# Stick-breaking prompt units: one of the last four panel steps before the third tail instead of two

## The edit

Of the last four steps of each unit's second panel, two stood before the third tail and two behind it. Now one stands before it and three behind it. The amount of work is unchanged, and nothing else moves.

```diff
                     panel(number + 1, slot4(2 * q + 1), 1, a_hi, a_lo, part=(0, 4))
                     tails(u, PROMPT_ORDER, prompt_tails,
-                          before_last=lambda: panel(number + 1, slot4(2 * q + 1), 1, a_hi, a_lo, part=(4, 6)))
-                    panel(number + 1, slot4(2 * q + 1), 1, a_hi, a_lo, part=(6, KT))
+                          before_last=lambda: panel(number + 1, slot4(2 * q + 1), 1, a_hi, a_lo, part=(4, 5)))
+                    panel(number + 1, slot4(2 * q + 1), 1, a_hi, a_lo, part=(5, KT))
```

## The computation

```python
def stick_breaking(q, k, v, q_pos, k_pos):
    z = jnp.einsum('bqhd,bkhd->bhqk', q.astype(jnp.float32), k.astype(jnp.float32)) * (HEAD_DIM ** -0.5)
    mask = k_pos[None, :] < q_pos[:, None]
    log_1m = jnp.where(mask, jax.nn.log_sigmoid(-z), 0.0)
    tail = lax.cumsum(log_1m, axis=log_1m.ndim - 1, reverse=True) - log_1m
    a = jnp.where(mask, jnp.exp(jax.nn.log_sigmoid(z) + tail), 0.0)
    o = jnp.einsum('bhqk,bkhd->bqhd', a, v.astype(jnp.float32))
    return o.astype(v.dtype)
...
    g = jax.nn.sigmoid(gates.astype(jnp.float32)).astype(x.dtype)
    merged = g[..., :D_MODEL] * (oa @ w_proj_a) + g[..., D_MODEL:] * (ob @ w_proj_b)
```

## Where the time went without the edit

| what | value |
|---|---|
| median of 3 runs | 827.5 us (826.42 to 828.25) |
| the profiled execution's own time | 826.33 us |
| its span | 824.5 us |
| granted TensorE clock, mean share of full speed | 0.998 |
| TensorE busy | 813.7 us (99%) |
| VectorE busy | 618.9 us (75%) |
| ScalarE busy | 388.1 us (47%) |
| GpSimd busy | 295.2 us (36%) |

### Its profile

One profiled execution on the slowest core, in us unless ns is written; L12 is line 12 of the kernel. 1 busy time (PEld: TensorE's weight loads), 2 busy tenths in 40 slices (PEclk: granted clock), 3 DMA queues, 4 the chain that ended last, 5 costly groups with the idle time before them and its releaser, 6 DMA issues.

```text
span 824.5 us, 15910 instructions
## 1 busy us (share of the span) xinstructions
PE 813.7 (99%) x6154; PEld 798.6 (97%) x6154; DVE 618.9 (75%) x1073; ACT 388.1 (47%) x668; POOL 295.2 (36%) x213
## 2 busy tenths in 40 slices
PE   9999999999999999999999999999999999999996
PEld 7999999999999999999999999999999999999995
DVE  4687876356879999876338988488966889488996
ACT  5657775244667758544342333233332333323532
POOL 2562222225545545344434300651035300552330
PEclk9999999999999999999999999999999999999999
DMA  9653112451112211143313113531134113412203
GB/s 285 240 165 99 52 52 66 153 166 52 53 53 87 65 51 51 51 169 125 103 55 100 52 52 104 153 102 53 51 107 147 51 51 102 147 57 78 75 2 115
DMA packets 68416, 78.16 MB, mean 95 GB/s; under 512 B 2536, under 2 KB 65040, under 8 KB 67984
## 3 DMA queue, kind: packets, MB, share of 16 engines
q1 hardware_dynamic: 68080, 76.92, 28.9%
q10 hardware_dynamic: 288, 0.60, 0.2%
HBM read 70.15 MB, written 8.93 MB: 96 GB/s over the span
## 4 chain that ended last, share of the span: by engine, by line
PE 91%; DVE 6%; issue 1%; ACT 1%; DMA 1%; DVEq 0%; SPq 0%; ACTq 0%
PE pan L1560 59%; PE pan L1775 12%; PE att L1775 11%; PE att L1713 1%; PE att L1686 1%; PE pan L1616 1%; PE att L1703 1%; PE att L1560 1%; DVE xT L1393 1%; DMA x_rows<-in_x_sample 1%; PE att L1855 1%; PE pan L1646 1%; DVE sq_sum L1492 0%; PE att L1742 0%; DVE x_out L1479 0%
## 5 line engine op out<-in xcount | busy, mean ns | idle before, releaser
L473 POOL TENSOR_TENSOR w_lo<-raw,w_hi 128x512 fp32r<-128x512 f32 x160 | 222.8, 1416 | 416.0 <-ACT w_hi L813 178.4
L1560 PE MATMUL pan<-a_hi,w_hi 128*128 128x288 f32 x624 | 134.0, 296 | 0.0
L1560 PE MATMUL pan<-a_lo,w_hi 128*128 128x288 f32 x624 | 133.4, 295 | 0.0
L1560 PE MATMUL pan<-a_hi,w_lo 128*128 128x288 f32 x624 | 132.8, 294 | 0.0
L1560 PE MATMUL pan<-h_lo,w_hi 128*128 128x288 f32 x512 | 109.5, 296 | 0.0
L1560 PE MATMUL pan<-h_hi,w_hi 128*128 128x288 f32 x512 | 109.4, 295 | 0.0
L1560 PE MATMUL pan<-h_hi,w_lo 128*128 128x288 f32 x512 | 108.8, 294 | 0.0
L1560 PEld LDWEIGHTS pan<-a_hi,w_hi 128*128 128x128 f32 x624 | 99.7, 188 | 1.0
L1560 PEld LDWEIGHTS pan<-a_hi,w_lo 128*128 128x128 f32 x624 | 100.0, 188 | 0.0
L1560 PEld LDWEIGHTS pan<-a_lo,w_hi 128*128 128x128 f32 x624 | 99.5, 188 | 0.0
L1775 PE MATMUL pan<-F_hi,w_hi 128*128 128x288 f32 x320 | 95.4, 298 | 0.6 <-DVE xT L1393 0.6
(11 more groups left out here) (279 smaller groups left out, 1750.5 us busy)
## 6 DMA issues: line engine op xcount, KB each, us to landing
raw<-in_w_in SPq DMA_DIRECT2D x34, 512.0 KB, 4.8
raw<-in_w_up SPq DMA_DIRECT2D x32, 512.0 KB, 4.5
raw<-in_w_down SPq DMA_DIRECT2D x32, 512.0 KB, 4.7
raw<-in_w_out SPq DMA_DIRECT2D x8, 512.0 KB, 4.1
x_spill<-xT SPq DMA_DIRECT2D x1, 2304.0 KB, 7.0
xT<-x_spill SPq DMA_DIRECT2D x1, 2304.0 KB, 10.4
x_rows<-in_x_prompt SPq DMA_DIRECT2D x4, 512.0 KB, 6.8
raw<-in_w_pa SPq DMA_DIRECT2D x4, 512.0 KB, 4.4
```

The costliest lines, as they stand in the source:

```text
L473: last = nc.gpsimd.tensor_tensor(w_lo[:, slot, k:k + 4, :], raw[:, rs, k:k + 4, j * P:(j + 1) * P], w_hi[:, slot, k:k + 4, :].bitcast(F32) ...
L1560: got = nc.tensor.matmul(out[:, h, 0:HALF], w, x[:, h * HALF:(h + 1) * HALF], start=first and n == 0, stop=last and n == 2)
```

## Expected

The prediction took TensorE to bound the stage; losses of about 2.1 us ahead of the third tail against 1.7 us gained behind it gave 827.9 us, no measurable change, with a range of 826.2 to 829.5 us.

## On the chip

About level: a run takes 0.21% more time than it did.

The changed kernel took 828.89 us (median of 20 runs) against 826.96 us for the kernel before in the same comparison (20 runs): a ratio of 1.0021 with a 95% interval of 1.0015 to 1.0028, about 1.7 us slower. The ratio leaves out one run of the changed kernel, which was in a slow state and took 4261 us. The profiled execution took 827.61 us, 1.28 us more than that of before; the amounts of work are the same.

What follows compares the result with a forecast made beforehand.

Steps and rivals of the forecast that it cites:

- the gain behind the tail: Ahead of the last value product: an extra step behind the third tail covers a wait of about 0.2 us, 1.7 us in eight units.
- the loss ahead of the tail: At the third tail, which can come no earlier than its split: 3.2 us read singly, about 2.1 us followed unit by unit.
- its timeline should hardly shift when TensorE falls behind: VectorE from the fifth unit on, late by its own gate work: a TensorE delay uses up the next unit's wait.
- The 0.4 us that had been forecast: TensorE's lag at the end of the eight units: losses of about 2.1 us against 1.7 gained.
- within 0.2%: Whole kernel: time within 0.2% of the kernel before, chance 0.66.
- slower by over 0.2%: Whole kernel: time more than 0.2% above the kernel before, chance 0.22.
- The strongest way to slower: VectorE shifts along with TensorE: the whole 3.2 us lost against 1.7 gained, 829.0 us or a little more.

## Looking back

### Why the prediction was right in its range and short on the loss

The main cause of the measured loss of about 1.7 us: with one panel step of 0.80 us less ahead of it, the third tail finds VectorE's split late, and GpSimd's work makes it late. With nearly all of GpSimd's work in the units left out, the same change turned from 1.7 us slower to 1.74 us faster (826.54 to 824.80 us), and the waits ahead of the tail were all but gone (0.2 us in one wait, against 2.9 us in seven).

**Right: the gain behind the tail.** The prediction said that a third step behind the third tail covers the wait ahead of the last value product, for 1.7 us in eight units. It does so in every unit; the gain was 1.40 us, 0.16 to 0.19 each, a little under the 0.2 us that the waits show.

**Right in sum, wrong in place: the loss ahead of the tail.** The prediction reckoned a loss of about 2.1 us ahead of the third tail, and 2.00 us was lost. That the sums agree is luck. The prediction put 0.6 and 0.8 us on the third and fourth unit, where 0.10 and 0.18 us were lost, and after that it let the losses be used up. In the third and fourth unit VectorE ran ahead: its splits ended 0.66 and 0.77 us sooner than before, so the tail lost little. In the fifth, sixth and seventh unit 0.64, 0.19 and 0.64 us were lost; a delay was used up only at the sixth unit's second tail (0.60 us, and the third tail then lost 0.79). With one step ahead in the last four units alone the kernel took 828.85 us (ratio 1.0018), in the first four alone 827.78 us (1.0003).

**The step that failed: "its timeline should hardly shift when TensorE falls behind".** This was said of VectorE, and it let TensorE's delay in one unit use up the wait of the next. VectorE's timeline did shift: from the third to the eighth unit its last split ended 0.66 and 0.77 us sooner, then 0.02 later, 0.27 sooner, and 0.52 and 0.18 later than before. So TensorE came to the fifth unit 0.13 us ahead of the kernel before, and not 0.8 us late, and there was no delay to use up the wait there. What shifted was in the main how VectorE's and GpSimd's work met. VectorE's chain from the first magnitude to the last split shrank by 0.6 us each in the third and fourth unit (12.69 to 12.09 and 12.86 to 12.25 us) and grew in the fifth and seventh (12.09 to 12.64 and 12.10 to 12.65 us).

The earlier tail gave earlier weights, and GpSimd's splits are released by those weights (L1239). Ahead of the fifth unit GpSimd started at 275.82 instead of 276.59, 0.77 us sooner, while VectorE began the unit only 0.53 us sooner; so a subtraction that had been first now came second. Timelines of the fifth unit, VectorE's and then GpSimd's rows, of the kernel before:

```profile
280.78 0.69 DVE L1216 TENSOR_TENSOR ob_lo<-obt,ob_lo 64x512 fp32r<-64x512 f32 x1
...
282.81 0.36 DVE L1152 CAST sp_hi<-sp 128x384 fp32r<-128x384 f32 x1
...
276.59 6.04 POOL L473 TENSOR_TENSOR w_lo<-raw,w_hi 128x512 fp32r<-128x512 f32 x4 [8.25 <-DVE sp_lo L1239]
```

and of the changed kernel:

```profile
280.26 1.69 DVE L1216 TENSOR_TENSOR ob_lo<-obt,ob_lo 64x512 fp32r<-64x512 f32 x1
...
283.29 1.38 DVE L1152 CAST sp_hi<-sp 128x384 fp32r<-128x384 f32 x1
...
275.82 5.57 POOL L473 TENSOR_TENSOR w_lo<-raw,w_hi 128x512 fp32r<-128x512 f32 x4 [8.26 <-DVE sp_lo L1239]
```

The same subtraction took 1.69 instead of 0.69 us, the cast 1.38 instead of 0.36, and GpSimd's four operations 5.57 instead of 6.04 us: the waiting had changed sides. The Trainium skill, page "SBUF — State Buffer", sections "Who interferes with whom" and "SBUF: two separate sides", states that a VectorE instruction with two inputs in SBUF contends with a GpSimd instruction that reads SBUF, and that whichever starts first has the shared pair of ports for the whole instruction. The trace agrees: 0.69 us for this subtraction where it is first, 1.69 us where it is second, and 0.68 to 0.69 us in all eight units with little GpSimd work.

What the longer chain cost differs by unit. In the seventh, VectorE began as before (315.01 against 315.04 us) and ended its last split 0.52 us later, and TensorE lost 0.64 us. In the fifth the longer chain only took up the earlier start: the split ended at 290.53 us, against 290.51 before. Nor is the long subtraction needed for a loss there: with one step ahead in the last four units alone it took 0.69 us, the chain 12.10 us, and TensorE lost 0.49 us; with one step ahead in the first four alone it took 1.69 us, the chain 12.64 us, and TensorE lost nothing, for two steps stood ahead of that tail. The split's lead of 0.48 us in the kernel before is shorter than the step of 0.80 us that was taken away.

Nor is this one order of two operations the whole story where it does cost: with GpSimd's start put one eviction later the subtraction took 1.28 us, later operations collided instead, and TensorE's waits for the splits were 3.5 us in place of 2.9. That GpSimd's work as a whole makes the split late is shown; which collision shifts which unit was read from traces only.

**Missing from the sum: the wait behind the last unit.** The prediction ended its sum with the eighth unit. Behind it TensorE has three steps to do before it needs the last `ob_lo`, the low part of the attention output, from VectorE. TensorE ended its units 0.63 us later than before, and `ob_lo` then took 1.61 us instead of 1.00, again beside GpSimd; TensorE idled there, which added 0.64 us. With one more step put in as cover the idle time was down to 0.05 us in the trace, and the kernel took 828.46 us (ratio 1.0007, against 1.0021; each in its own comparison with the kernel before). The 0.4 us that had been forecast, the 0.64 us here and a gain smaller by 0.3 us, less 0.1 us on the tails, make up the 1.27 us of the profile. The ratio of the timed runs gives another half a microsecond; which part of the kernel that comes from, one profile cannot tell.

**The time itself.** The forecast was 0.4 us more than the kernel before, called no measurable change. The kernel took about 1.7 us more, and the interval of 1.0015 to 1.0028 is clear of 1. The ratio of 1.0021 lies just over the line between "within 0.2%" (chance 0.66) and "slower by over 0.2%" (0.22), with an interval on both sides of it. The strongest way to slower, the whole 3.2 us lost against 1.7 gained, was priced at 829.0 us and so came near the median of 828.89 us by luck: 2.00 us was lost at the tails and 1.40 us gained, and the rest came from behind the last unit.

### What to carry to other kernels

When a step of cover is moved from one side of a wait to the other, read the lead (from the operand's end to its use) in every unit and not in one: a step of 0.80 us is free where the lead is 1.97 us (the second unit), and cost 0.64 us where it had been 0.48 us (the fifth). Where VectorE and GpSimd work at the same time, VectorE's timeline is no fixed thing to reckon from: an earlier release of GpSimd can make an operation second that was first. End the sum behind the loop, at the first wait that follows it.

### What the runs showed of the hardware that was not expected

In four of the eight profiles TensorE ran through a stretch evenly slower at a granted clock of 1.00: with the extra cover behind the last unit its lag against the kernel before grew steadily from 0.65 to 1.28 us between 354 and 432 us, about 0.8% of the stretch, and then stayed. The profile with the last four units alone has one of 0.6 us from 580 to 616 us, that with GpSimd's later start has two of 0.6 us, from 580 to 616 and from 676 to 712 us, and that with one step ahead and little GpSimd work has one of 0.6 us from 480 to 522 us. The window view of the first of these, and of the kernel before in the same window (the number of matmuls is in brackets, the granted clock behind it):

```profile
354.00:432.00 78.00, 78.00 (x592) 1.00 0.35 119
```

```profile
354.00:432.00 78.00, 78.00 (x598) 1.00 0.35 119
```

The engine is busy throughout and no wait is shown; no run here says what slows it. It is as large as what was to be measured, so a difference under a microsecond between two profiles has to be located before it is believed.
